# A selective-scan stage on one Trainium2 core: the gated norm's elementwise work moved from GpSimd to VectorE and ScalarE

## The chip, the cores and the metric

The kernel runs on one core of a Trainium2 chip. The metric is the device time of one execution in microseconds (us); each figure is the median of several executions. The five engines are TensorE (PE in the profile; PEld is its weight load), VectorE (DVE), ScalarE (ACT), GpSimd (POOL) and SyncE (SP). Each takes its own instructions in order, and they wait for each other on semaphores.

## The reference

Two transformer-like blocks over 256 tokens of width 1024, all in fp32. The change lies in the first block's state-space branch, its scan and gated group norm:

```python
def gated_group_rms_norm(y, z, w, groups):
    g = y.astype(jnp.float32) * jax.nn.silu(z.astype(jnp.float32))
    gs = g.reshape(*g.shape[:-1], groups, -1)
    gs = gs * lax.rsqrt(jnp.mean(jnp.square(gs), axis=-1, keepdims=True) + EPS)
    return (gs.reshape(g.shape) * w.astype(jnp.float32)).astype(y.dtype)

# in ssd_scan, for each chunk:
    decay = jnp.exp(jnp.where(causal, seg, -jnp.inf))
    cb = jnp.einsum('bign,bjgn->bgij', C_c, B_c)
    y_intra = jnp.einsum('bgij,bghij,bjghp->bighp', cb, decay, x_c)

# in ssd_branch:
    y = ssd_scan(xs, dt, A, Bm, Cm)
    y = y + xs.astype(jnp.float32) * d_skip.astype(jnp.float32)[:, None]
    return gated_group_rms_norm(y, z, norm_w, SSM_GROUPS)

# in first_block:
    mixed = (jax.nn.sigmoid(gate_a) * (y_a @ w_branch_gm[l])
             + jax.nn.sigmoid(gate_b) * (y_b @ w_branch_ssm[l]))
```

There are 32 heads of 64 channels in 8 groups. The kernel works on pairs of heads (16 turns), and a group is two pairs, or two blocks of 128 channels by 256 tokens.

## The kernel before

**Weights and their two parts.** All dense products run on weights cut into panels of 128 x 2048 fp32. A panel is loaded by SyncE into one of four slots of `raw`. For each half (128 x 1024) ScalarE makes the high part `w_hi` (L1300, a rounding copy) and VectorE the low part `w_lo = raw - w_hi` (L1861). TensorE multiplies low and high parts with the operand's high and low parts (L890 to L893, 24 matmuls a half). `w_hi` and `w_lo` hold two panels each, so a half is split (`split_half(q + SPLIT, half)`, SPLIT = 2) after TensorE has used the same half two panels before:

```python
                    if sl < DEEP:
                        need(act, half_used, 2 * (q - SPLIT) + half + 1)
```

VectorE's `w_lo` waits in turn for ScalarE's `w_hi` (`panel_hi`).

**The scan's turns.** Sixteen turns n (`PAIRS`), one pair of heads each. Into them are put 24 halves of other panels (gate_a, gate_b and branch_gm), two in an even turn and one in an odd one (`fill_halves`). Every engine has its own hand-written order over the turns:

- TensorE, even turn: scores C B^T of a group and the transposes of its inputs (L1096 to L1103), two halves, and from turn 4 the mean of squares of group (n - 4)/2 (L1126, `group_sums`), which waits for `y_added`. Odd turn: one half, and the outputs of both pairs (L1117, L1118), which wait for the decayed scores (`m_done`) and the skips.
- ScalarE: exponentials of two pairs' decays (L1644, `decays`) at an even turn; at an odd one the gaps of the running sums for the next two pairs (L1581, `decay_gaps`), once their rows have landed; the high parts of the halves; evictions of gate_a and gate_b from PSUM through Tanh (L1528), which free banks that TensorE fills next; in turn 11 the logs and roots of four groups' variances (`y_roots`); from turn 13 the high parts of the outputs (L1658, `y_hi`).
- VectorE: skips (L2373), causal mask (L2358), tokens times dt (L2365), decayed scores (L2351), low parts of the halves, variances (L2380), norms (L2386), the gate products (L2402) and, behind a few panels, a modulation panel (L2191, two big instructions and a small add, L2197).
- GpSimd: the rows of running sums spread over all partitions by DMA (L620, `rows_in`), each after the exponential that frees its slot; and per block gating (L600) and squares (L604), per group the sum of its two squares (L609), from turn 13 the low parts of the outputs (L614, `y_lo`); once a copy of `c_row` (L644).

TensorE's loop, which the change leaves as it is:

```python
            for n in range(PAIRS):
                if n == 8:
                    pe.wait_ge(S["silu_done"], SSM_GROUPS)
                if n % 2 == 0:
                    scores_and_tokens(n // 2)
                for q, half in fill_halves(n):
                    plan_half(q, half, YA if DENSE[q][0] == "branch_gm" else H)
                if n % 2 == 0 and n >= 4:
                    group_sums((n - 4) // 2)
                if n % 2:
                    head_outputs(n - 1)
                    head_outputs(n)
```

**After the turns** come eight panels of branch_ssm (two groups of outputs, four panels deep), each pair of which needs the normed outputs of two more groups (`y_lo`); the sums of groups 6 and 7 stand behind the second and third of these panels.

## Time and profile before

| what | value |
| --- | --- |
| median of 3 runs | 1501.1 us (1500.8 to 1502.56) |
| the profiled execution | 1504.72 us |
| its span in the profile | 1503.0 us |
| mean granted TensorE clock | 0.996 |
| TensorE matmul busy | 1467.3 us, 98% |
| VectorE busy | 1104.3 us, 73% |
| ScalarE busy | 835.0 us, 56% |
| GpSimd busy | 189.2 us, 13% |

The profiled execution took 1.7 us more than its span, and 3.6 us more than the median. Matmuls overlap, so a busy TensorE may still start them at less than full rate. Times in the rows are counted from the span's start. The scan's turns lie from about 224 to 321 us, branch_ssm behind them to about 370 us.

### The profile page before, as it was taken

How to read it: one execution, taken by the hardware profiler on the slowest of the kernel's cores; microseconds unless marked ns; L12 is line 12 of the kernel's file. 1: busy time of each engine (PE TensorE's matmuls, PEld its weight loads, DVE VectorE, ACT ScalarE, POOL GpSimd, SP SyncE). 2: the span in 40 equal slices, each digit the busy share in tenths (PEclk: the TensorE clock that was granted, in tenths of full speed). 3: DMA queues.
4: the chain of work that ended last, by engine and by line, in shares of the span. 5: the costliest groups of instructions: out<-in, count | busy, mean ns of one | idle time of the engine just before them, and what ended most of it. 6: DMA issues, size and time to landing. Idle time of an engine off the chain costs nothing.

```text
span 1503.0 us, 25468 instructions
## 1 busy us (share of the span) xinstructions
PE 1467.3 (98%) x10189; PEld 1357.3 (90%) x10189; DVE 1104.3 (73%) x1463; ACT 835.0 (56%) x1144; POOL 189.2 (13%) x169
## 2 busy tenths in 40 slices
PE   8999999999999999999999989999999999999997
PEld 7999998999988899888998978889988898988887
DVE  7788897887987757666596687665876558886654
ACT  5655566655655446555464566544655444665533
POOL 0030003562000010000130030001300013030001
PEclk9999999999999999999999999999999999999998
DMA  8967656644555755555554444555454554445551
GB/s 326 372 223 281 233 212 240 220 160 169 202 193 196 272 179 194 193 181 189 193 175 162 145 164 169 194 196 185 180 186 182 192 196 141 169 169 194 195 181 73
DMA packets 43400, 295.93 MB, mean 197 GB/s; under 512 B 5052, under 2 KB 7228, under 8 KB 8750
## 3 DMA queue, kind: packets, MB, share of 16 engines
q1 hardware_dynamic: 40574, 280.24, 51.6%
q0 software_dynamic: 2736, 14.41, 2.7%
q8 instruction: 66, 1.08, 0.3%
q14 instruction: 24, 0.20, 0.0%
HBM read 291.44 MB, written 3.19 MB: 196 GB/s over the span
## 4 chain that ended last, share of the span: by engine, by line
PE 79%; DVE 12%; ACT 4%; issue 2%; DMA 1%; POOL 1%; ACTq 0%; SPq 0%; DVEq 0%; POOLq 0%
PE banks L706 27%; PE banks L708 14%; PE banks L721 5%; PE banks L724 5%; PE banks L723 5%; PE banks L890 4%; PE banks L893 4%; PE banks L892 4%; DVE deep_lo L1861 4%; DVE w_lo L1861 1%; PE banks L908 1%; PE banks L909 1%; PE banks L910 1%; DMA rows<-cum_rows 1%; ACT deep_hi L1300 1%
## 5 line engine op out<-in xcount | busy, mean ns | idle before, releaser
L1861 DVE TENSOR_TENSOR deep_lo<-raw,deep_hi 128x1024 fp32r<-128x1024 f32 x386 | 462.0, 1246 | 107.4 <-ACT deep_hi L1300 103.6
L706 PE MATMUL banks<-H,deep_hi 128*128 128x512 f32 x1504 | 523.4, 393 | 5.9 <-DVE deep_lo L1861 4.4
L1300 ACT ACTIVATE deep_hi<-raw 128x1024 fp32r<-128x1024 f32 x386 | 381.4, 1048 | 139.9 <-DMA raw<-in_panels 133.8
L708 PE MATMUL banks<-H,deep_lo 128*128 128x256 f32 x1504 | 420.9, 280 | 0.0
L706 PEld LDWEIGHTS banks<-H,deep_hi 128*128 128x128 f32 x1504 | 282.5, 188 | 71.1 <-DVE deep_lo L1861 7.0
L708 PEld LDWEIGHTS banks<-H,deep_lo 128*128 128x128 f32 x1504 | 282.4, 188 | 0.0
L1861 DVE TENSOR_TENSOR w_lo<-raw,w_hi 128x1024 fp32r<-128x1024 f32 x104 | 137.4, 1333 | 49.8 <-ACT w_hi L1300 49.6
L706 PE MATMUL banks<-HH,deep_hi 128*128 128x512 f32 x480 | 166.6, 392 | 0.0
L1300 ACT ACTIVATE w_hi<-raw 128x1024 fp32r<-128x1024 f32 x104 | 109.1, 1057 | 72.6 <-PE banks L893 59.2
L890 PE MATMUL banks<-H,w_lo 128*128 128x256 f32 x512 | 146.3, 286 | 1.6 <-ACT gate_a L1528 1.6
L893 PE MATMUL banks<-H,w_hi 128*128 128x256 f32 x512 | 144.4, 282 | 0.0
L892 PE MATMUL banks<-H,w_hi 128*128 128x256 f32 x512 | 144.4, 282 | 0.0
L723 PE MATMUL banks<-HH,deep_hi 128*128 128x256 f32 x480 | 134.4, 280 | 0.0
L724 PE MATMUL banks<-HH,deep_hi 128*128 128x256 f32 x480 | 134.4, 280 | 0.0
L721 PE MATMUL banks<-HH,deep_lo 128*128 128x256 f32 x480 | 134.4, 280 | 0.0
L708 PE MATMUL banks<-HH,deep_lo 128*128 128x256 f32 x480 | 134.3, 280 | 0.0
L1905 DVE TENSOR_TENSOR ev<-banks,ev 128x1024 f32<-128x1024 f32 x47 | 57.5, 1223 | 70.2 <-ACT ev L1336 70.2
L706 PEld LDWEIGHTS banks<-HH,deep_hi 128*128 128x128 f32 x480 | 90.2, 188 | 19.8
L1336 ACT ACTIVATE ev<-banks 128x1024 f32<-128x1024 f32 x47 | 48.1, 1023 | 100.7 <-PE banks L708 100.7
L890 PEld LDWEIGHTS banks<-H,w_lo 128*128 128x128 f32 x512 | 97.3, 190 | 2.5 <-ACT gate_a L1528 1.8
L892 PEld LDWEIGHTS banks<-H,w_hi 128*128 128x128 f32 x512 | 97.3, 190 | 0.1
L893 PEld LDWEIGHTS banks<-H,w_hi 128*128 128x128 f32 x512 | 97.3, 190 | 0.0
(366 smaller groups left out, 2847.6 us busy)
## 6 DMA issues: line engine op xcount, KB each, us to landing
raw<-in_panels SPq DMA_DIRECT2D x265, 1024.0 KB, 4.8
rows<-cum_rows POOLq DMA_DIRECT2D x16, 384.0 KB, 4.4
late_w<-in_panels POOLq DMA_DIRECT2D x4, 1024.0 KB, 6.4
bias_rows<-rev POOLq DMA_DIRECT2D x1, 2048.0 KB, 8.4
XS<-in_x_t SPq DMA_DIRECT2D x4, 256.0 KB, 4.9
near<-bias_rows POOLq DMA_DIRECT2D x8, 128.0 KB, 2.4
out_t<-XS SPq DMA_DIRECT2D x4, 256.0 KB, 2.6
ws<-in_ws_t POOLq DMA_DIRECT2D x1, 512.0 KB, 11.0
```

Source lines behind the costliest of these rows:

```text
L706: pe.matmul(bank, high(place)[:, at:at + P], operand[:, kk, :, :].rearrange("p a t -> p (a t)"), start=starts and c == chunks[0], stop=False)
L708: return pe.matmul(bank[:, 0:T], low(place)[:, at:at + P], operand[:, kk, 0, :], start=False, stop=stops and c == chunks[-1])
L721: pe.matmul(acc, low(place)[:, at:at + P], operand[:, kk, 0, :], start=starts and c == chunks[0], stop=False)
L723: pe.matmul(acc, high(place)[:, at:at + P], operand[:, kk, 1, :], start=False, stop=False)
L724: return pe.matmul(acc, high(place)[:, at:at + P], operand[:, kk, 0, :], start=False, stop=stops and c == chunks[-1])
L890: pe.matmul(acc, low(q)[:, at:at + P], operand[:, k, 0, :], start=p == 0 and c == 0 and b % 2 == 0, stop=False)
L892: pe.matmul(acc, high(q)[:, at:at + P], operand[:, k, 1, :], start=False, stop=False)
L893: last = pe.matmul(acc, high(q)[:, at:at + P], operand[:, k, 0, :], start=False, stop=p == panels - 1 and c == 3 and b % 2 == 1)
L1300: act.activation(high(sl)[:, w], raw[:, r, w], ACT.Copy).then_inc(panel_hi, 1)
L1336: act.activation(to, banks[:, BANKS * G:BANKS * G + BANKS, T:2 * T], ACT.Copy).then_inc(S["rest_kept"], 1)
L1861: vec.tensor_tensor(low(sl)[:, w], raw[:, r, w], high(sl)[:, w], ALU.subtract).then_inc(panel_lo, 1)
L1905: vec.tensor_tensor(to, group_banks(G), to, ALU.add).then_inc(taken, 1)
```

## The change

GpSimd keeps the rows' transfers and the copy of `c_row` in the scan, and loses all arithmetic of the norm. VectorE gates a whole group at once (`gated`, 128 x 512) and adds the squares (`squares_added`), both at the end of an even turn, and makes the low parts of the outputs (`y_lo`). ScalarE squares a group at once (`squared`) at the end of an odd turn. On ScalarE the odd turn's half now stands ahead of the two gap groups.

```diff
--- before.py
+++ after.py
@@ -170,6 +170,7 @@
 FILL = AT["gate_a", 0, 0]
 ROW_SLOTS = 2
 HIDDEN_BEHIND = (0, 1, 3, 4)
+LOW_BEHIND = (0, 1, 2, 4, 5)
 
 
 def fill_halves(n):
@@ -595,25 +596,6 @@
             pool.wait_ge(S["bs_split"], 1)
 
 
-            def gating(m):
-                pool.wait_ge(S["y_skip"], m + 1)
-                pool.tensor_tensor(xbc[:, m, :], xbc[:, m, :], z_t[:, m, :], ALU.mult).then_inc(S["y_gated"], 1)
-                pool.wait_ge(S["y_gated"], m + 1)
-                if m >= 4:
-                    pool.wait_ge(S["y_sums"], m // 2 - 1)
-                pool.tensor_tensor(sq[:, m % 4, :], xbc[:, m, :], xbc[:, m, :], ALU.mult).then_inc(S["y_sq"], 1)
-
-            def squares_added(g):
-                at = 2 * (g % 2)
-                pool.wait_ge(S["y_sq"], 2 * (g + 1))
-                pool.tensor_tensor(sq[:, at, :], sq[:, at, :], sq[:, at + 1, :], ALU.add).then_inc(S["y_added"], 1)
-
-            def y_lo(g):
-                two = slice(2 * g, 2 * g + 2)
-                pool.wait_ge(S["y_hi"], g + 1)
-                pool.tensor_tensor(YB[:, two, 1, :], xbc[:, two, :], YB[:, two, 0, :], ALU.subtract)\
-                    .then_inc(S["y_lo"], 1)
-
             def rows_in(n):
 
                 pair = cum_rows[2 * n:2 * n + 2, :].rearrange("(o h) t -> o (h t)", o=1)
@@ -629,27 +611,15 @@
             diagonal = causal.rearrange("p (a i) -> p a i", i=P)[:, 0:3:2, :]
             pool.affine_select(out=diagonal, in_=diagonal, compare_op=ALU.is_ge, fill=0.0, base=0,
                                pattern=[[0, 2], [1, P]], channel_multiplier=-1).then_inc(S["causal_set"], 1)
-            for n in range(PAIRS):
-                if n >= 2 and n % 2 == 0:
-                    gating(n - 2)
-                if n + ROW_SLOTS < PAIRS:
-                    pool.wait_ge(S["exp_done"], n + 1)
-                    rows_in(n + ROW_SLOTS)
-                if n >= 2 and n % 2:
-                    gating(n - 2)
-                    squares_added((n - 3) // 2)
-                if n == 7:
+            for n in range(0, PAIRS, 2):
+                for r in range(2):
+                    if n + r + ROW_SLOTS < PAIRS:
+                        pool.wait_ge(S["exp_done"], n + r + 1)
+                        rows_in(n + r + ROW_SLOTS)
+                if n == 6:
                     pool.wait_ge(S["c_rowed"], 1)
                     pool.wait_ge(S["cb_done"], 4)
                     pool.tensor_copy(c_late, c_row[:, :]).then_inc(S["c_moved"], 1)
-                if n >= 13:
-                    y_lo(n - 13)
-            gating(PAIRS - 2)
-            gating(PAIRS - 1)
-            y_lo(3)
-            squares_added(SSM_GROUPS - 1)
-            for g in range(4, SSM_GROUPS):
-                y_lo(g)
 
             pool.wait_ge(half_used, 2 * FIRST_PANEL[INDEX["out"]])
             row = HEADS * BIAS_COLS - 1
@@ -1653,6 +1623,13 @@
                 act.activation(st[:, at:at + count, :], st[:, at:at + count, :], ACT.Exp, scale=-0.5)\
                     .then_inc(S["y_root"], count)
 
+            def squared(g):
+                at = 2 * (g % 2)
+                act.wait_ge(S["y_gated"], g + 1)
+                if g >= 2:
+                    act.wait_ge(S["y_sums"], g - 1)
+                act.activation(sq[:, at:at + 2, :], xbc[:, 2 * g:2 * g + 2, :], ACT.Square).then_inc(S["y_sq"], 1)
+
             def y_hi(g):
                 act.wait_ge(S["y_f"], 2 * (g + 1))
                 act.activation(YB[:, 2 * g:2 * g + 2, 0, :], xbc[:, 2 * g:2 * g + 2, :], ACT.Copy).then_inc(S["y_hi"], 1)
@@ -1662,9 +1639,6 @@
                 if n % 2 == 0:
                     decays(n)
                     decays(n + 1)
-                elif n + 1 < PAIRS:
-                    decay_gaps(n + 1)
-                    decay_gaps(n + 2)
                 for q, half in fill_halves(n):
                     name, g, p = DENSE[q]
                     ends = p == 1 and half == 1 and name in ("gate_a", "gate_b")
@@ -1677,6 +1651,11 @@
                     split_half(q + SPLIT, half)
                     if ends:
                         evict(gate, ACT.Tanh, name, g, 1, 0.5)
+                if n % 2 and n + 1 < PAIRS:
+                    decay_gaps(n + 1)
+                    decay_gaps(n + 2)
+                if n % 2 and n >= 3:
+                    squared((n - 3) // 2)
                 if n == 11:
                     y_roots(0, 4)
                 if n >= 13:
@@ -1688,6 +1667,8 @@
                 n = q - AT["branch_ssm", 0, 0]
                 for half in range(2):
                     split_half(q + SPLIT, half)
+                if n == 0:
+                    squared(SSM_GROUPS - 1)
                 for half in range(2):
                     if p == 3:
                         view = MX[:, BANKS * g + 2 * half:BANKS * g + 2 * half + 2, 0, :]
@@ -2373,6 +2354,22 @@
                 vec.scalar_tensor_tensor(xbc[:, m, :], xbc[:, m, :], cols[:, at:at + 1], banks[:, output_bank(m), 0:T],
                                          ALU.mult, ALU.add).then_inc(S["y_skip"], 1)
 
+            def gated(g):
+                two = slice(2 * g, 2 * g + 2)
+                vec.wait_ge(S["y_skip"], 2 * (g + 1))
+                vec.tensor_tensor(xbc[:, two, :], xbc[:, two, :], z_t[:, two, :], ALU.mult).then_inc(S["y_gated"], 1)
+
+            def squares_added(g):
+                at = 2 * (g % 2)
+                vec.wait_ge(S["y_sq"], g + 1)
+                vec.tensor_tensor(sq[:, at, :], sq[:, at, :], sq[:, at + 1, :], ALU.add).then_inc(S["y_added"], 1)
+
+            def y_lo(g):
+                two = slice(2 * g, 2 * g + 2)
+                vec.wait_ge(S["y_hi"], g + 1)
+                vec.tensor_tensor(YB[:, two, 1, :], xbc[:, two, :], YB[:, two, 0, :], ALU.subtract)\
+                    .then_inc(S["y_lo"], 1)
+
             def y_variance(g):
                 vec.wait_ge(S["y_sums"], g + 1)
                 if g >= 4:
@@ -2446,10 +2443,19 @@
                         mod_behind(q + SPLIT)
                     if ends:
                         gate_times(g, 1)
+                if n >= 2 and n % 2 == 0:
+                    gated((n - 2) // 2)
+                if n >= 4 and n % 2 == 0:
+                    squares_added((n - 4) // 2)
+                if n >= 14:
+                    y_lo(n - 14)
                 if n >= 12:
                     y_normed(n - 12)
             skip(PAIRS - 2)
             skip(PAIRS - 1)
+            gated(SSM_GROUPS - 1)
+            squares_added(SSM_GROUPS - 2)
+            y_lo(2)
             for q in range(AT["branch_ssm", 0, 0], len(DENSE)):
                 name, g, p = DENSE[q]
                 n = q - AT["branch_ssm", 0, 0]
@@ -2460,6 +2466,10 @@
                         mixed(g, half)
                     else:
                         split_half(q + SPLIT, half)
+                if n == 0:
+                    squares_added(SSM_GROUPS - 1)
+                if n in LOW_BEHIND:
+                    y_lo(3 + LOW_BEHIND.index(n))
                 if n in HIDDEN_BEHIND:
                     y_normed(4 + HIDDEN_BEHIND.index(n))
                 if p == 3:
```

How the instructions move is shown at three places. Line numbers are each file's own; those of the changed kernel are lower by up to 30.

VectorE, turn 4, before. In order: skips of pairs 2 and 3, mask, tokens times dt, decayed scores, `w_lo` of the first half, decayed scores, `w_lo` of the second half, and then turn 5's variance.

```order
L2373 SCALAR_TENSOR_TENSOR xbc<-xbc,cols,banks 128x256 [waits y_done] x2
L2358 TENSOR_TENSOR cb<-banks,part 128x384 [waits m_done,cb_done]
L2365 TENSOR_TENSOR XS<-banks,dtv 128x256 [waits y_done,xt_done]
L2365 TENSOR_TENSOR XS<-banks,dtv 128x256
L2351 TENSOR_TENSOR ev<-ev,cb 128x768 [waits cb_copied,exp_done]
L1861 TENSOR_TENSOR w_lo<-raw,w_hi 128x1024 [waits panel_hi]
L2351 TENSOR_TENSOR ev<-ev,cb 128x768 [waits cb_copied,exp_done]
L1861 TENSOR_TENSOR w_lo<-raw,w_hi 128x1024 [waits panel_hi]
L2380 TENSOR_SCALAR st<-banks 128x256 [waits y_sums]
```

The same turn in the changed kernel:

```order
L2332 TENSOR_TENSOR ev<-ev,cb 128x768 [waits cb_copied,exp_done]
L1842 TENSOR_TENSOR w_lo<-raw,w_hi 128x1024 [waits panel_hi]
L2360 TENSOR_TENSOR xbc<-xbc,z_t 128x512 [waits y_skip]
L2365 TENSOR_TENSOR XS<-XS 128x256 [waits y_sq]
L2377 TENSOR_SCALAR st<-banks 128x256 [waits y_sums]
```

The gating of group 1 (`xbc<-xbc,z_t`) and the sum of squares of group 0 (`XS<-XS`) stand behind the turn's second `w_lo`. This sum of squares is the one that TensorE's group sum of turn 4 waits for.

ScalarE, turn 3 and the start of turn 4, before: gaps of pair 4 and of pair 5, then `w_hi` of the turn's half, then both exponentials.

```order
L1581 ACTIVATE rows<-rows,dtv 128x256 [waits rows_landed_0]
L1581 ACTIVATE rows<-rows,dtv 128x128
L1581 ACTIVATE rows<-rows,dtv 128x256
L1581 ACTIVATE rows<-rows,dtv 128x128
L1581 ACTIVATE rows<-rows,dtv 128x256 [waits rows_landed_1]
L1581 ACTIVATE rows<-rows,dtv 128x128
L1581 ACTIVATE rows<-rows,dtv 128x256
L1581 ACTIVATE rows<-rows,dtv 128x128
L1300 ACTIVATE w_hi<-raw 128x1024 [waits half_used]
L1644 ACTIVATE ev<-rows 128x768 [waits y_done,decay_gaps] x2
```

In the changed kernel:

```order
L1270 ACTIVATE w_hi<-raw 128x1024 [waits half_used]
L1551 ACTIVATE rows<-rows,dtv 128x256 [waits rows_landed_0]
L1551 ACTIVATE rows<-rows,dtv 128x128
L1551 ACTIVATE rows<-rows,dtv 128x256
L1551 ACTIVATE rows<-rows,dtv 128x128
L1551 ACTIVATE rows<-rows,dtv 128x256 [waits rows_landed_1]
L1551 ACTIVATE rows<-rows,dtv 128x128
L1551 ACTIVATE rows<-rows,dtv 128x256
L1551 ACTIVATE rows<-rows,dtv 128x128
L1631 ACTIVATE XS<-xbc 128x2x256 [waits y_gated]
L1614 ACTIVATE ev<-rows 128x768 [waits y_done,decay_gaps] x2
```

`w_hi` has moved ahead of the eight gap instructions, and the square of group 0 stands between them and the exponentials.

GpSimd from the end of turn 1, before:

```order
L620 DMA rows<-cum_rows 128x768 [waits exp_done] x2
L600 TENSOR_TENSOR xbc<-xbc,z_t 128x256 [waits y_skip]
L604 TENSOR_TENSOR XS<-xbc 128x256 [waits y_gated]
L620 DMA rows<-cum_rows 128x768 [waits exp_done] x2
L600 TENSOR_TENSOR xbc<-xbc,z_t 128x256 [waits y_skip]
L604 TENSOR_TENSOR XS<-xbc 128x256 [waits y_gated]
L609 TENSOR_TENSOR XS<-XS 128x256 [waits y_sq]
```

In the changed kernel, from its first two rows to the first instruction behind the scan:

```order
L602 DMA rows<-cum_rows 128x768 [waits cum_stored]
L602 DMA rows<-cum_rows 128x768
L609 MEMSET part 128x384
L612 AFFINE_SELECT part<-part 128x2x128 [waits causal_clear]
L602 DMA rows<-cum_rows 128x768 [waits exp_done] x8
L622 COPY xbc<-c_row 128x1024 [waits cb_done,c_rowed]
L602 DMA rows<-cum_rows 128x768 [waits exp_done] x6
L628 DMA near<-bias_rows 128x256 [waits half_used]
```

The transfers wait for the exponentials alone; no instruction that waits for VectorE stands between them.

## Rows read from the trace of the kernel before

**Rows 1.** Page, part 1: busy us (share of the span) xinstructions of each engine.

```profile
PE 1467.3 (98%) x10189; PEld 1357.3 (90%) x10189; DVE 1104.3 (73%) x1463; ACT 835.0 (56%) x1144; POOL 189.2 (13%) x169
```

**Rows 2.** Waits of PE, 215:400 us. Columns: us in total, times, longest us.

```profile
PE banks L1117 <- DVE ev L2351: 2.8, 4, 1.3
...
PE banks L890 <- ACT gate_a L1528: 1.6, 1, 1.6
...
PE banks L890 <- ACT gate_b L1528: 1.2, 1, 1.2
...
PE banks L1126 <- DVE st L2380: 1.0, 1, 1.0
...
PE banks L890 <- DVE xbc L2373: 0.9, 1, 0.9
```

**Rows 3.** Timeline of PE, 291.6:304 us. Columns: start us, us, engine, line, operation, out<-in.

```profile
291.83 0.59 PE L1126 MATMUL banks<-XS,gmean_w 128*128 128x256 f32 x2
...
295.20 0.66 PE L1117 MATMUL banks<-ev,XS 128*64 128x256 f32 x4
...
297.81 0.36 PE L890 MATMUL banks<-YA,w_lo 128*128 128x256 f32 x1
...
303.53 0.59 PE L1126 MATMUL banks<-XS,gmean_w 128*128 128x256 f32 x2
```

**Rows 4.** Timeline of ACT, 280:350 us.

```profile
292.09 1.06 ACT L1300 ACTIVATE w_hi<-raw 128x1024 fp32r<-128x1024 f32 x1 [0.41 <-PE banks L893]
...
295.79 2.88 ACT L1581 ACTIVATE rows<-rows,dtv 128x256 f32<-128x256 f32 x8 [2.65 <-DMA rows<-cum_rows]
...
299.65 1.28 ACT L1650 ACT_TABLE_LOAD   x1
...
303.06 1.56 ACT L1644 ACTIVATE ev<-rows 128x768 f32<-128x768 f32 x2
...
344.63 1.06 ACT L1300 ACTIVATE w_hi<-raw 128x1024 fp32r<-128x1024 f32 x1 [0.78 <-PE banks L893]
```

**Rows 5.** Timeline of DVE, 260:350 us.

```profile
267.49 2.13 DVE L1861 TENSOR_TENSOR w_lo<-raw,w_hi 128x1024 fp32r<-128x1024 f32 x1
...
272.50 2.05 DVE L2191 SCALAR_TENSOR_TENSOR raw<-raw,c_row 128x1024 f32<-128x1024 f32 x1
...
345.72 1.23 DVE L1861 TENSOR_TENSOR w_lo<-raw,w_hi 128x1024 fp32r<-128x1024 f32 x1 [0.60 <-ACT w_hi L1300]
```

**Rows 6.** Groups by form of DVE, 225:375 us: busy us, mean ns | idle before.

```profile
L1861 DVE TENSOR_TENSOR w_lo<-raw,w_hi 128x1024 fp32r<-128x1024 f32 x36 | 52.5, 1466 | 24.4 <-ACT w_hi L1300 24.3
...
L2351 DVE TENSOR_TENSOR ev<-ev,cb 128x768 f32<-128x768 f32 x16 | 17.2, 1079 | 3.3 <-ACT ev L1644 3.3
...
L2365 DVE TENSOR_TENSOR XS<-banks,dtv 128x256 f32<-128x256 f32 x16 | 6.0, 414 | 0.0
...
L2412 DVE TENSOR_TENSOR ev<-ev,gate_a 128x512 f32<-128x512 f32 x4 | 2.8, 692 | 0.1
```

**Rows 7.** Groups by form of ACT, 225:375 us.

```profile
L1658 ACT ACTIVATE YB<-xbc 128x512 fp32r<-128x512 f32 x8 | 5.0, 628 | 16.1 <-DVE xbc L2386 16.1
```

**Rows 8.** Chain of waits, 215:400 us. Columns: start us, us, what.

```profile
250.19 2.30 DVE raw L2191 x4
```

**Rows 9.** Timeline of POOL, 260:350 us.

```profile
268.60 1.49 POOL L604 TENSOR_TENSOR XS<-xbc 128x256 f32<-128x256 f32 x1
```

**Rows 10.** Windows: stretch, us, busy (x) of PE PEld DVE ACT POOL, PEclk, DMA, GB/s.

```profile
75.00:85.00 10.00, 10.00 (x75) 10.00 (x75) 9.59 (x8) 3.10 (x4) 9.84 (x6) 0.83 0.66 220
...
80.00:82.00 2.00, 2.00 (x11) 2.00 (x11) 2.00 (x2) 0.00 (x0) 2.00 (x2) 0.50 0.38 86
...
1492.50:1495.00 2.50, 0.34 (x2) 0.00 (x0) 2.20 (x7) 0.83 (x2) 0.00 (x0) 1.00 0.00 0
...
1495.00:1497.00 2.00, 0.00 (x0) 0.00 (x0) 2.00 (x7) 1.27 (x3) 0.00 (x0) 0.58 0.00 0
```

**Rows 11.** Timeline of PE, 869:873 us.

```profile
871.87 0.70 PE L806 MATMUL banks<-part,mean_w 128*128 128x256 f32 x2 [2.51 <-DVE part L1956]
```

## The prediction

> **What bounds the kernel now.** I read the engines' busy shares first [rows 1]: TensorE is busy 98% of the span, VectorE 73%, ScalarE 56%, GpSimd 13%. So only what makes TensorE wait counts. Next, TensorE's waits between 215 and 400 us, the stretch that holds the scan [rows 2]: for decayed scores 2.8 us, for two gate evictions 1.6 and 1.2, for a variance 1.0, for a skip 0.9. That is 7.5 us. About 0.6 of the first is the scan's very first score, whose making the change leaves alone, so at most 6.9 us can be won. Last, TensorE's own timeline of one undisturbed pair of turns [rows 3]. It starts with a group sum at 291.83. Then come the odd turn's half, the outputs at 295.20, scores and transposes, two halves from 297.81, and the next group sum at 303.53: a period of 11.7 us with no idle before the sum. One half takes (303.53 - 297.81)/2 = 2.86 us.
>
> **What the change puts in that sum's way.** Group sum (n-4)/2 stands on TensorE behind the two halves of even turn n and ahead of turn n+1's half. It waits for `y_added`. GpSimd gave that in odd turn n-1, a whole pair's work earlier. Now VectorE gives it in turn n itself, behind its last `w_lo` of that turn. That `w_lo` needs ScalarE's `w_hi`, and `w_hi` waits (`half_used`) until TensorE has used the half two panels earlier, which is the very half in front of the sum. So each sum must wait a full round trip. All of TensorE's later halves and outputs queue behind it, and VectorE's and ScalarE's next waits are on those halves, so the loss isn't hidden.
>
> *The round trip.* Counted from where the sum would start: `w_hi` starts 0.26 later (292.09 against 291.83) [rows 3, 4]. `w_lo` starts 1.09 after `w_hi` (345.72 against 344.63) and takes 1.23, of which I count 1.15 before the next instruction [rows 4, 5]. Gating two blocks is a 128x512 tensor_tensor, priced by the 692 ns one, about 0.65 in a queue; adding squares is 128x256, priced by the 414 ns one [rows 6]. With 0.05 to cross to TensorE: 0.26 + 1.09 + 1.15 + 0.65 + 0.40 + 0.05 = **3.6 us**. Bounds are 3.2 (the last two overlap more) and 4.0.
>
> *Whether ScalarE and VectorE are ready by then.* Time 0 is the sum. The odd half ends at 3.3; `w_hi`, now ahead of the gaps, ends at 4.5; the eight gap instructions (2.88) end at 7.4; the square (0.63, by the 128x512 copy) at 8.0; two exponentials (1.56) at 9.5 [rows 3, 4, 7]. The next `w_hi` ends at 10.5, `w_lo` at 11.7, the second score product at 12.6 (I take 0.95; its mean of 1.08 has GpSimd's slowing in it) [rows 6]. The last `w_lo` can't start before 11.7 + 0.26 + 1.09 = 13.05. So a plain pair loses 3.6 and no more. The rows of `cum` have landed long before, since GpSimd now issues them right behind the exponentials. That takes away ScalarE's wait for them (2.65 in this pair) [rows 4], which lay off TensorE's path except where a gate eviction stood behind it.
>
> *Two pairs lose more.* In turn 6 a modulation panel (2.3 us for its two big instructions, 2.5 with the small add) stands between the second score product and the last `w_lo` [rows 8]: 12.6 + 2.5 + 1.15 + 0.65 + 0.40 + 0.05 = 17.35, less 11.7 makes 5.6. GpSimd's copy of `c_row` also falls here. One such instruction took 2.05 beside it, against half of 2.3 [rows 5]. Two that lose as much make 1.8, none 0; I take 1.4, one wholly and one half beside it. That is **7.0**. In turn 12 the logs and roots stand ahead of the exponentials (299.65 to 303.06, 3.4 us) [rows 4] and two gate products of 128x512, 0.69 each [rows 6], stand among VectorE's work. Exponentials end at 12.9, `w_hi` at 13.9 and 14.9, and VectorE, one piece after another from the first score product (13.1), ends at about 18.9: **7.2**. Turns 4, 8, 10 and 14 are plain: 4 x 3.6 = 14.4. At the end, the last low part stands behind `w_lo` of the sixth branch panel: 0.3 + 1.09 + 1.15 + 0.65 = 3.2 against one half of 2.86, **0.4**. Sum of new waits: **29.0 us**, bounds 25 (3.2 for every plain trip, nothing for the copy and the last part) and 32.
>
> *What is given back.* Decayed scores 2.2 of 2.8: VectorE reaches both products well ahead of the outputs. First gate eviction 0.95 of 1.6: one `w_hi` is taken from in front of it. Second 1.2: it would end at 10.1, TensorE wants it at 8.8 + 1.4 = 10.2, so between 0 and 1.2. Variance 1.0 and skip 0.9: GpSimd's slowing of VectorE is gone. Together **6.3** [rows 2].
>
> *VectorE's own account.* While GpSimd computes, both get slower: a `w_lo` took 2.13 where 1.23 is its own time, and GpSimd's square of the same moment 1.49 [rows 5, 9]. In the scan's stretch `w_lo` alone loses 36 x (1466 - 1230) ns = 8.5 us, and score products and norms lose too. VectorE takes on 8 x 0.69 + 8 x 0.41 + 8 x 0.69 = 14.3 us, so it is at most 6 us busier, and it sat idle 24.4 us there waiting for `w_hi` [rows 6]. Neither side enters the sum. The Trainium skill, page SBUF — State Buffer, section "SBUF: two separate sides", says that VectorE and GpSimd share a port pair as an exclusive lock and the loser fully blocks; the trace agrees (2.13 against 1.23). By that rule alone, moving the work would be free and only the 6.3 would count.
>
> **The clock.** Granted 1.00 in all of the scan's stretch. It was at the lower level (0.50, 1.2 GHz) in a stretch where TensorE started 11 matmuls in 2 us, against 17 at the full spacing (24 in 2.86 us). That fall lasted 3.4 us (a mean of 0.83 over 10 us), which at this rate costs 3.4 x (1 - 11/17), some 1.2 us; spacing that doubled would cost 1.7. I take 1.5 for each. At the kernel's end it fell some 2.5 us after the last matmul, yet it held through an idle of 2.51 us in mid-kernel [rows 10, 11]. Six idle stretches of 3.6 to 7.2 us are longer than either. I take falls behind both long ones and half of the short ones: 4 x 1.5 = **6 us**, bounds 0 and 9. The Trainium skill, page TensorE: Matmul & The Clock Gate, section "What's actually happening", says that "the default state is throttled, and activity releases the throttle"; by it every one of the six would end at 1.2 GHz, the 9.
>
> **Sum.** 29.0 - 6.3 + 6 = 28.7 us. The profiled execution took 1504.7 (span 1503.0), which would give 1533.4; the median of the runs is 1501.1, which gives **1530 us**.
>
> **Rivals.**
> (a) *The clock holds.* For: it held over 2.51 us. Against: the fall at the end. 29.0 - 6.3 gives 1524. Chance 0.28.
> (b) *ScalarE's queue becomes the bound in every pair.* A rows transfer that lands late, or squares ahead of the exponentials, would push the score products behind 12.6. It decides from 0.5 us of delay on, the distance to 13.05. With 1 us more in six pairs and six falls of the clock: 1501.1 + 29.0 + 6 + 9 - 6.3 = 1539. Chance 0.15.
> (c) *The round trip stays off the path, and the kernel is faster.* This is so if VectorE gives the sum of squares ahead of the turn's `w_lo`, within TensorE's two halves (5.7 us). Then only the returns stay, and the port argument holds: 1501.1 - 6.3 = 1495. Against it stands VectorE's order, where the sum of squares comes behind both halves of its turn. Chance 0.05.
> (d) *The change does not move the wait*: the sums' adds come in time for half of the turns and gains equal losses, 1501. Nothing in the order differs between the turns that would do so. Chance 0.02.
> My forecast (both long waits and some short ones lower the clock) has 0.50.
>
> **Numbers.** The measurement tells about 0.2% (3 us) from no change. The range takes in (a) and the forecast with their bounds ((a) at its lowest is 1501.1 + 25 - 6.9 = 1519) and reaches to (b)'s middle: 1518 to 1540. Faster 0.05, same 0.02, slower 0.93.
>
> **What would show it.** Right: six waits of TensorE for VectorE's `XS` add, four near 3.6 us and those of turns 6 and 12 near 7; GpSimd almost idle in the scan; `w_lo` at 1.23 there; waits for gate_b, skip and variance gone; granted clock below 1.00 in some stretches. Wrong: no such waits (then the order on VectorE isn't what binds), or a first wait longer than 5 us in a plain turn (then (b)).

## The result, and the profile after

The changed kernel takes **1533.7 us** (median of 4 runs, 1531.4 to 1535.8) against 1501.8 us (4 runs, 1500.8 to 1504.8): a ratio of 1.0208, interval [1.019, 1.0226]. It is slower by 32 us. The profiled execution took 1535.8 us, its span is 1534.0 us, 31.0 more than the span before.

The busy shares of the changed kernel (page, part 1), against [rows 1]:

```profile
PE 1477.8 (96%) x10189; PEld 1367.9 (89%) x10189; DVE 1103.4 (72%) x1487; ACT 839.2 (55%) x1152; POOL 134.0 (9%) x121
```

TensorE has the same 10,189 matmuls and is busy 10.5 us longer with them. VectorE has 24 instructions more and is no busier. GpSimd lost 55 us of work. None of this is the loss itself; for that, TensorE's waits between 215 and 430 us (us in total, times, longest), against [rows 2]:

```profile
PE banks L1096 <- DVE XS L2365: 26.1, 6, 6.7
PE banks L860 <- ACT gate_a L1498: 1.0, 1, 1.0
PE banks L1087 <- DVE ev L2332: 0.6, 1, 0.6
PE banks L860 <- DVE YB L2370: 0.2, 1, 0.2
```

TensorE's mean-of-squares sums of a group (L1096, the "group sums") wait six times for VectorE's sum of squares (L2365), 26.1 us in all. The waits for gate_b, the variance and the skip are gone, and of the waits for decayed scores only the first is left. So 7.5 us of old waits became 1.6, and 26.3 us of new ones came: +20.4 us. With the 10.5 us of longer busy time that is 30.9 of the 31.0 us.

Three timelines show one plain round trip, that of turn 4 (start, duration, engine, line, tiles). TensorE:

```profile
252.29 0.28 PE L863 MATMUL banks<-H,w_hi 128*128 128x256 f32 x1
255.91 0.70 PE L1096 MATMUL banks<-XS,gmean_w 128*128 128x256 f32 x2 [3.34 <-DVE XS L2365]
```

ScalarE:

```profile
252.60 1.06 ACT L1270 ACTIVATE w_hi<-raw 128x1024 fp32r<-128x1024 f32 x1 [0.80 <-PE banks L863]
```

VectorE:

```profile
253.69 1.23 DVE L1842 TENSOR_TENSOR w_lo<-raw,w_hi 128x1024 fp32r<-128x1024 f32 x1
254.84 0.68 DVE L2360 TENSOR_TENSOR xbc<-xbc,z_t 128x512 f32<-128x512 f32 x1
255.44 0.42 DVE L2365 TENSOR_TENSOR XS<-XS 128x256 f32<-128x256 f32 x1
```

TensorE's last matmul ends at 252.57. That frees the half for ScalarE's `w_hi` (252.60). VectorE follows with `w_lo`, the gating (L2360) and the add (L2365), and TensorE goes on at 255.91. Each engine waits for the one before it, with nothing beside it.

The clock over two of the six waits and one stretch between (windows: stretch, us, busy (x) of PE PEld DVE ACT POOL, granted PE clock, DMA share, GB/s):

```profile
240.00:252.00 12.00, 12.00 (x104) 11.47 (x104) 11.29 (x18) 9.42 (x17) 1.08 (x2) 1.00 0.87 322
252.00:256.00 4.00, 0.66 (x6) 0.46 (x5) 3.86 (x5) 1.54 (x2) 0.00 (x0) 1.00 0.87 328
256.00:258.00 2.00, 2.00 (x11) 1.95 (x12) 0.43 (x1) 0.00 (x0) 0.00 (x0) 0.69 0.74 291
258.00:260.00 2.00, 2.00 (x11) 2.00 (x11) 0.00 (x0) 0.00 (x0) 0.00 (x0) 0.50 0.54 225
260.00:264.00 4.00, 4.00 (x36) 3.47 (x35) 1.84 (x3) 2.93 (x7) 0.00 (x0) 0.98 0.02 4
...
269.00:274.00 5.00, 0.39 (x4) 0.19 (x2) 4.97 (x8) 1.06 (x1) 0.00 (x0) 0.98 0.88 289
274.00:280.00 6.00, 4.67 (x20) 4.49 (x21) 1.70 (x4) 0.60 (x1) 0.00 (x0) 0.50 0.54 194
280.00:282.00 2.00, 2.00 (x18) 1.73 (x19) 0.00 (x0) 0.69 (x1) 0.00 (x0) 0.84 0.00 0
```

The clock is at its full 2.4 GHz through the short wait and falls to 1.2 GHz behind it. There TensorE starts 11 matmuls in 2 us, where it starts 17 in the same time at the full clock (104 in 12 us). At the long wait the fall begins earlier, 0.2 us before 274 (5 x 0.02/0.5), while TensorE is still idle: its group sum starts at 275.33. The fall behind the short wait lasts 3.4 us (2 x 0.31/0.5 + 2 + 4 x 0.02/0.5), the one at the long wait 6.8 us (5 x 0.02/0.5 + 6 + 2 x 0.16/0.5). All six waits have such a fall; over 215 to 430 us the granted clock is 0.94, which is what four falls of 3.4 us and two of 6.8 make (27.2 x 0.5 / 215 = 0.06).

VectorE's groups by form between 225 and 405 us, against [rows 6] (busy, mean ns | idle before):

```profile
L1842 DVE TENSOR_TENSOR w_lo<-raw,w_hi 128x1024 fp32r<-128x1024 f32 x36 | 44.6, 1245 | 44.0 <-ACT w_hi L1270 43.5
L2332 DVE TENSOR_TENSOR ev<-ev,cb 128x768 f32<-128x768 f32 x16 | 15.2, 953 | 10.3 <-ACT ev L1614 10.3
```

With GpSimd's arithmetic gone, the same 36 `w_lo` take 1245 ns each, 7.9 us less in all, and the score products 953 ns.

### The profile page after: what moved, and what is told of

Same layout as the page of the kernel before. It is cut to its first block, busy times and chain, and to the rows that moved or that the text cites. A ratio compares the mean times of both kernels' runs of the same rounds, so it can differ in the third digit from the quotient of the medians.

```text
span 1534.0 us, 25446 instructions
## 1 busy us (share of the span) xinstructions
PE 1477.8 (96%) x10189; PEld 1367.9 (89%) x10189; DVE 1103.4 (72%) x1487; ACT 839.2 (55%) x1152; POOL 134.0 (9%) x121
## 4 chain that ended last, share of the span: by engine, by line
PE 82%; DVE 11%; ACT 4%; issue 1%; DMA 1%; POOL 0%; ACTq 0%; SPq 0%; DVEq 0%; POOLq 0%
PE banks L676 27%; PE banks L678 14%; PE banks L860 5%; PE banks L863 5%; PE banks L862 5%; PE banks L691 5%; PE banks L693 5%; PE banks L694 5%; DVE deep_lo L1842 3%; PE banks L878 1%; PE banks L879 1%; PE banks L880 1%; ACT deep_hi L1270 1%; PE banks L763 1%; PE banks L764 1%
## 5 line engine op out<-in xcount | busy, mean ns | idle before, releaser
L1842 DVE TENSOR_TENSOR deep_lo<-raw,deep_hi 128x1024 fp32r<-128x1024 f32 x386 | 461.9, 1246 | 107.6 <-ACT deep_hi L1270 103.9
L1842 DVE TENSOR_TENSOR w_lo<-raw,w_hi 128x1024 fp32r<-128x1024 f32 x104 | 129.5, 1255 | 69.6 <-ACT w_hi L1270 68.9
L863 PE MATMUL banks<-H,w_hi 128*128 128x256 f32 x512 | 146.3, 286 | 0.0
L862 PE MATMUL banks<-H,w_hi 128*128 128x256 f32 x512 | 146.3, 286 | 0.0
L862 PEld LDWEIGHTS banks<-H,w_hi 128*128 128x128 f32 x512 | 99.6, 195 | 0.2
L863 PEld LDWEIGHTS banks<-H,w_hi 128*128 128x128 f32 x512 | 99.4, 194 | 0.0
## 6 DMA issues: line engine op xcount, KB each, us to landing
ws<-in_ws_t POOLq DMA_DIRECT2D x1, 512.0 KB, 10.8
```

Source lines behind the costliest of these rows:

```text
L862: pe.matmul(acc, high(q)[:, at:at + P], operand[:, k, 1, :], start=False, stop=False)
L863: last = pe.matmul(acc, high(q)[:, at:at + P], operand[:, k, 0, :], start=False, stop=p == panels - 1 and c == 3 and b % 2 == 1)
L1842: vec.tensor_tensor(low(sl)[:, w], raw[:, r, w], high(sl)[:, w], ALU.subtract).then_inc(panel_lo, 1)
```

## The experiments

Two theories had to be told apart. **Place**: the loss is the round trip that the late sum of squares puts in front of six group sums, plus the clock's falls behind these waits. **Engine**: the loss comes from VectorE and ScalarE doing GpSimd's work, or from their fuller queues. A third question is what gave time back.

Times are medians, ratios are to the kernel before on the same chip (its medians there were 1501.9, 1502.6 and 1503.9 us).

### All six sums of squares early

```diff
@@ VectorE, turn n, behind tokens_times_dt (and no longer at the turn's end)
+                if n in (4, 6, 8, 10, 12, 14):
+                    squares_added((n - 4) // 2)
...
-                if n >= 4 and n % 2 == 0:
-                    squares_added((n - 4) // 2)
```

> VectorE adds the squares ahead of the turn's decayed scores instead of behind its last w_lo; all else as in the changed kernel. Theory (the sum of squares comes a round trip too late, and the clock falls because TensorE idles there): all six waits for it go, the granted clock stays at 1.00, and only what was given back is left, 1.5 us of scan waits: some 5 to 7 us under the kernel before, about 1495. Rival (VectorE and ScalarE have become too full with the work of GpSimd): other waits of TensorE take the place of the six, for the decayed scores above all, and the time stays over 1505.

Measured: **1497.3 us**, ratio 0.9969 [0.9958, 0.9979], 36 us less than the change. One instruction of 0.41 us in each of six turns was moved on its own engine. VectorE's timeline in turn 4:

```profile
246.12 0.74 DVE L2346 TENSOR_TENSOR XS<-banks,dtv 128x256 f32<-128x256 f32 x2
246.78 0.41 DVE L2365 TENSOR_TENSOR XS<-XS 128x256 f32<-128x256 f32 x1
```

and TensorE's, where the group sum follows the last matmul at once:

```profile
248.26 0.28 PE L863 MATMUL banks<-H,w_hi 128*128 128x256 f32 x1
248.37 0.59 PE L1096 MATMUL banks<-XS,gmean_w 128*128 128x256 f32 x2
```

The sum of squares ends 1.2 us before it is wanted. The waits between 215 and 430 us:

```profile
PE banks L860 <- DVE YB L2370: 1.2, 2, 1.0
PE banks L860 <- ACT gate_a L1498: 1.0, 1, 1.0
...
PE banks L1087 <- DVE ev L2332: 0.6, 1, 0.6
```

All six are gone. This is the theory of place: the same engines do the same work.

### The waits filled with useless matmuls

TensorE runs 27, 48, 27, 27, 54 and 27 matmuls of an identity into the unused half of a bank where it would wait (they add work and change no output). From turn 6 on they first wait for the earlier variance to be read.

```diff
                 if n % 2 == 0 and n >= 4:
+                    if n > 4:
+                        pe.wait_ge(S["y_var"], (n - 4) // 2)
+                    for _ in range({4: 27, 6: 48, 8: 27, 10: 27, 12: 54, 14: 27}[n]):
+                        pe.matmul(banks[:, 3, T:2 * T], ident_r[:, :], ident_r[:, :].unsqueeze(1).to_broadcast([P, 2, P]),
+                                  start=True, stop=True)
                     group_sums((n - 4) // 2)
```

> The changed kernel with 27, 48, 27, 27, 54 and 27 matmuls of no use on TensorE ahead of the six group sums, nearly as long as the waits there. Theory (part of the loss is the clock): the waits shrink to under 0.5 us each but the sums start no later, the granted clock stays at 1.00 in the scan, and the time falls by the 10 us that TensorE's busy time grew, to about 1523. Rival (the waits are all of it, and the clock's falls cost nothing on the path): the time stays within 2 us of the changed kernel's 1533.7.

Measured: **1523.9 us**, ratio 1.014 [1.0123, 1.0158]: 9.8 us less than the change, for 210 matmuls more. The stretch from 215 to 430 us:

```profile
215.00:430.00 215.00, 211.50 (x1744) 203.90 (x1743) 160.02 (x244) 127.29 (x204) 15.93 (x26) 1.00 0.51 182
```

The granted clock is 1.00 where the change has 0.94, and the waits for `XS` sum to 0.6 us. The round trips are still there, hidden behind matmuls that do nothing, so what the falls cost stands alone: about 10 us. The two profiles give it fall by fall. From one group sum to the next, the filled version is 1.5 us shorter behind each short wait (17.87 against 19.42 us behind the first) and 2.35 behind each long one (15.35 against 17.71 behind turn 6's), 10.8 us for the six.

### Four early, two late

```diff
+                if n in (4, 8, 10, 14):
+                    squares_added((n - 4) // 2)
...
-                if n >= 4 and n % 2 == 0:
+                if n in (6, 12):
                     squares_added((n - 4) // 2)
```

> The sum of squares is early in the plain turns 4, 8, 10 and 14 and left late in turns 6 and 12. Theory (each late sum costs its own wait and its own fall of the clock): two waits of 5.9 and 6.7 us stay, with two falls of the clock of 6.8 us each that cost about 2.7 us each: 1495 + 12.6 + 5.4 = 1513. Rival (the late sums cost less when they are few, as the slack of the turns between takes them up): under 1508.

Measured: **1514.1 us**, ratio 1.0075 [1.006, 1.0091]. TensorE's waits:

```profile
PE banks L1096 <- DVE XS L2365: 12.7, 2, 6.8
```

The two long waits cost 16.8 us over the version without any (1514.1 - 1497.3): 12.7 of waiting, the rest the clock. The four plain ones are then worth 19.6 us (1533.7 - 1514.1): 13.5 of waiting and about 6 of clock. In this version the two long waits sum to 12.7 us, and in the changed kernel to 12.6 (26.1 less 13.5), and each has its fall of 6.8 us: a late sum costs the same whether its neighbours are late or not.

### GpSimd adds the squares again

Only `squares_added` goes back to GpSimd, at the start of the even turn ahead of its transfers; gating and low parts stay on VectorE, squares on ScalarE.

```diff
@@ GpSimd
             for n in range(0, PAIRS, 2):
+                if n >= 4:
+                    squares_added((n - 4) // 2)
                 for r in range(2):
...
+            squares_added(SSM_GROUPS - 2)
+            squares_added(SSM_GROUPS - 1)
```

> GpSimd adds the squares, ahead of its transfers of the same turn; gating, squares and low parts stay off it. Theory (only the place of the add matters, not its engine): no wait of TensorE for it, 1495 to 1497, the same as with VectorE's early add within 2 us; one w_lo or score product per pair may be slowed by GpSimd's add by up to 0.9 us with nothing waiting for it. Rival (any arithmetic left on GpSimd slows VectorE on the path): 3 us or more over the early add on VectorE.

Measured: **1496.5 us**, ratio 0.9967 [0.9955, 0.9979], the same as with VectorE adding early. It is the place of the add that counts, whichever of these two engines makes it.

### ScalarE's order alone, taken out and put in

First the early version with the gaps ahead of the odd half again, then the kernel before with the half ahead of the gaps. The second one's edit (the first is its reverse):

```diff
@@ ScalarE, turn n
-                elif n + 1 < PAIRS:
-                    decay_gaps(n + 1)
-                    decay_gaps(n + 2)
                 for q, half in fill_halves(n):
...
+                if n % 2 and n + 1 < PAIRS:
+                    decay_gaps(n + 1)
+                    decay_gaps(n + 2)
```

> The kernel with all six sums of squares added early (e1), with ScalarE's other edit undone: the decay gaps stand ahead of the odd turn's panel half again, as in the kernel before. Theory (the returned waits for gate_a, the low parts and VectorE's parts come partly from the half standing ahead of the gaps): the waits for gate_a grow from 1.0 back towards 1.6, and each odd turn's half is evicted about 3 us later where it comes ready early, so 1498 to 1500 us against e1's 1497.3. Rival 1 (the order on ScalarE is worth nothing, the half comes ready after the gaps would be done anyway): 1497.3 plus or minus 1. Rival 2 (the new order delays the decay gaps and with them the exponentials, so that undoing it gains): 1495 to 1496.

Measured: **1497.4 us**, ratio 0.9975 [0.9964, 0.9986]. The wait for gate_a went back to 1.5 us as the theory said, but the time stayed at that of the early version (ratio 0.9969 there, and the intervals overlap). The first rival holds: here the order is worth nothing that can be measured.

> The kernel before with one part of the change alone: ScalarE takes the odd turn's panel half ahead of its decay gaps. Theory (most of what came back in the change came from GpSimd no longer holding VectorE's port and from its transfers leaving sooner): 1501 to 1502 us, the waits for gate_a 1.0 instead of 1.6, the others as before. Rival (ScalarE's order is what gave the time back): 1497 to 1499 us.

Measured: **1498.4 us**, ratio 0.9973 [0.9962, 0.9984]. My theory missed: this order alone gives the kernel before 4 us. Its waits in the scan:

```profile
PE banks L1117 <- DVE ev L2351: 1.1, 2, 0.7
PE banks L890 <- DVE xbc L2373: 1.0, 1, 1.0
PE banks L890 <- ACT gate_a L1528: 0.9, 1, 0.9
PE banks L1126 <- DVE st L2380: 0.9, 1, 0.9
```

The wait for gate_b is gone, and 1.7 of the 2.8 us for decayed scores.

### GpSimd's order alone

The kernel before, with both pairs' row transfers at the start of the even turn; GpSimd keeps all its arithmetic.

```diff
@@ GpSimd, turn n
+                if n % 2 == 0:
+                    for r in range(2):
+                        if n + r + ROW_SLOTS < PAIRS:
+                            pool.wait_ge(S["exp_done"], n + r + 1)
+                            rows_in(n + r + ROW_SLOTS)
                 if n >= 2 and n % 2 == 0:
                     gating(n - 2)
-                if n + ROW_SLOTS < PAIRS:
-                    pool.wait_ge(S["exp_done"], n + 1)
-                    rows_in(n + ROW_SLOTS)
```

> The kernel before with one part of the change alone: on GpSimd the row transfers of both pairs are issued at the start of the even turn, ahead of the gating, squares and sums, which it keeps. Theory (the wait for the decayed scores, 2.8 us in all, comes from rows issued behind GpSimd's gating): 2.2 of it goes, so about 1499.5 to 1500 us; the waits for gate_b, variance and skip stay or grow by some tenths, since the gating now stands behind the waits for the exponentials. Rival 1 (that wait came from VectorE being slowed by the shared port): 1501 to 1502 us, the wait stays at 2.8. Rival 2 (the gating held back behind the exponentials brings waits of TensorE for the sums of squares): over 1503 us.

Measured: **1497.8 us**, ratio 0.9965 [0.9954, 0.9976], a gain larger than the theory's. Its waits in the scan:

```profile
PE banks L892 <- ACT gate_a L1530: 1.5, 1, 1.5
...
PE banks L1128 <- DVE st L2382: 0.9, 1, 0.9
PE banks L1119 <- DVE ev L2353: 0.6, 1, 0.6
```

2.2 us of the wait for decayed scores went, as expected, but gate_b and the skip went too. The timelines ahead of the eviction of gate_b that TensorE waited for tell why. Before, GpSimd:

```profile
277.83 0.74 POOL L600 TENSOR_TENSOR xbc<-xbc,z_t 128x256 f32<-128x256 f32 x1 [4.36 <-DVE xbc L2373]
...
279.20 1.11 POOL L620 DMA_DIRECT2D rows<-cum_rows  x2
```

and ScalarE:

```profile
284.47 2.88 ACT L1581 ACTIVATE rows<-rows,dtv 128x256 f32<-128x256 f32 x8 [4.56 <-DMA rows<-cum_rows]
287.26 1.04 ACT L1300 ACTIVATE w_hi<-raw 128x1024 fp32r<-128x1024 f32 x1
288.21 1.56 ACT L1644 ACTIVATE ev<-rows 128x768 f32<-128x768 f32 x2
289.67 0.57 ACT L1528 ACTIVATE gate_b<-banks 128x512 f32<-128x512 f32 x1
```

The same instructions of ScalarE with the rows first:

```profile
278.04 1.48 ACT L1583 ACTIVATE rows<-rows,dtv 128x256 f32<-128x256 f32 x4
280.00 1.49 ACT L1583 ACTIVATE rows<-rows,dtv 128x256 f32<-128x256 f32 x4 [0.48 <-DMA rows<-cum_rows]
281.40 1.04 ACT L1302 ACTIVATE w_hi<-raw 128x1024 fp32r<-128x1024 f32 x1
282.34 1.56 ACT L1646 ACTIVATE ev<-rows 128x768 f32<-128x768 f32 x2
284.61 0.60 ACT L1530 ACTIVATE gate_b<-banks 128x512 f32<-128x512 f32 x1 [0.70 <-PE banks L895]
```

Before, GpSimd issued the transfers behind a gating that had waited 4.36 us for VectorE, and ScalarE sat 4.56 us waiting for the rows, with a half, the exponentials and the eviction of gate_b queued behind; TensorE waited 1.2 us for that eviction. With the rows early ScalarE waits 0.48 us for them, and the eviction waits only for TensorE. From 225 to 330 us ScalarE's waits for rows sum to 19.8 us before, 3.4 with the rows first and 0.8 with ScalarE's order of the last section. So late transfers on GpSimd, gaps behind them on ScalarE and everything behind the gaps are one chain, and either order breaks it.

### Both orders, GpSimd keeping its arithmetic

The last two edits together.

> The kernel before with both edits of order (GpSimd's row transfers at the start of the even turn, ScalarE's odd panel half ahead of its decay gaps), while GpSimd keeps all of its arithmetic. Each of the two alone gave 4 to 5 us. Theory (the two free the same chain, rows issued late, so decay gaps late, so the panel half behind them late): they don't add up, 1497 to 1498 us, and the stretch of the scan lasts about 104 us from its first decayed product to its last group sum, as with either. That is also what the new division of work gives with its sums placed early, so that the division itself is worth nothing within 1 us. Rival (they are two separate gains): about 1493 us.

Measured: **1500.5 us**, ratio 0.9979 [0.9968, 0.9989]. They don't add up, as I expected, but 1497 to 1498 was too low: measured between the landmarks given below, the two together are even 2.5 and 1.4 us behind either alone (one profile each). One wait is new, in turn 14, behind a longer `w_lo`, and the wait of 1.0 us for a skip, gone with GpSimd's order alone, is there again. TensorE's waits, then VectorE's and GpSimd's timelines there:

```profile
PE banks L1119 <- DVE ev L2353: 2.6, 3, 1.6
```

```profile
308.99 2.30 DVE L1863 TENSOR_TENSOR w_lo<-raw,w_hi 128x1024 fp32r<-128x1024 f32 x1
311.22 1.47 DVE L2353 TENSOR_TENSOR ev<-ev,cb 128x768 f32<-128x768 f32 x1
```

```profile
308.83 1.39 POOL L614 TENSOR_TENSOR YB<-xbc,YB 128x512 fp32r<-128x512 f32 x1 [0.64 <-ACT YB L1660]
310.18 1.70 POOL L600 TENSOR_TENSOR xbc<-xbc,z_t 128x256 f32<-128x256 f32 x1
```

GpSimd's low part and gating fall beside VectorE's `w_lo` and score product, which take 2.30 and 1.47 us instead of 1.2 and 0.95, and TensorE waits 1.6 us for the second.

### The first two low parts early as well

The early version, with `y_lo(n - 14)` of turns 14 and 15 moved ahead of the halves' low parts.

```diff
@@ VectorE, turn n
+                if n >= 14:
+                    y_lo(n - 14)
                 for q, half in fill_halves(n):
...
                     gated((n - 2) // 2)
-                if n >= 14:
-                    y_lo(n - 14)
```

> The version e1 (sums of squares added early) with VectorE's first two low parts of the outputs also moved earlier, ahead of the panel halves' low parts of turns 14 and 15. In e1 TensorE waits 1.2 us for those two (1.0 and 0.2). Theory (place alone counts): that wait goes and nothing new comes, 1496.0 to 1496.5 us against e1's 1497.3. Rival (the panel half's low part behind it is now late by up to 0.6 us each, or the decay product behind it): no gain, 1497 to 1498 us.

> The version e7 once more, unchanged, on the same chip as e9, to compare the two: theory, 1495 to 1496.5 us, 1 to 2 us less than e9, since its waits in the scan are 2.2 us where the versions with GpSimd's arithmetic keep about 3.0. Rival (the 1495.0 of e7 was chance): 1497 to 1498 us, no difference from e9.

Measured: **1495.0 us**, ratio 0.996 [0.9946, 0.9974], and the second time, on the chip of the last experiment, **1494.9 us**, ratio 0.9946 [0.9931, 0.996]. This is the fastest version, 39 us below the change. I had expected 1496.0 to 1496.5, and 1 to 2 us less than the version with both orders. Its wait for low parts is 0.2 us where the early version has 1.2, and by the medians it is 5.6 us under the version with both orders on the same chip; the two intervals don't touch. By the next section's landmarks 3.4 of these are the kernel's.

### A difference that is not the kernel's

The two executions profiled of this last version took 1495.1 and 1498.5 us, though the program is the same. A window near the start, the first one's:

```profile
16.00:20.00 4.00, 4.00 (x26) 3.31 (x26) 3.52 (x7) 3.35 (x8) 0.00 (x0) 1.00 0.92 360
```

and the second one's:

```profile
16.00:20.00 4.00, 4.00 (x11) 2.76 (x11) 3.50 (x7) 3.24 (x7) 0.00 (x0) 1.00 0.95 363
```

In the second, TensorE starts 11 matmuls instead of 26 in the same 4 us, and its clock falls once near 80 us (granted 0.79 from 76 to 84 us, 1.00 in the first). It comes to the first decayed product 3.2 us later (230.5 against 227.3, first starts of that line's matmuls). Both starts occur with several kernels here, so spans of single profiles compare badly within 4 us. Medians of 6 or 12 runs carry some of it too. The twelve runs with both orders lie at 1497.0 to 1497.9 (four) and 1499.3 to 1501.9 (eight), the six of the fastest version on that chip at 1494.0 to 1495.6 (four) and 1498.0 to 1498.5 (two). The lowest differ by 3.1 us and the highest by 3.4, so part of the medians' 5.6 seems to be only how often each kernel met either start. What is safe is a stretch between two landmarks. From the first start of the decayed products to the last start of the group sums it is 110.0 us before, 140.6 after (both with the slower start), 104.1 with the sums early, 105.0 with ScalarE's order, 103.9 with GpSimd's, 106.4 with both, and 103.0 in both profiles of the fastest version, 3.4 less than with both orders.

## Why the prediction was right, and where it was off

**What binds: right.** The sum of squares behind the turn's last `w_lo` makes each group sum wait a round trip, in exactly the six turns named, and moving that one add undoes it (1497.3 us).

**The plain round trip: close.** I had 3.6 us; TensorE was idle 3.34, 3.34, 3.40 and 3.40. The trip itself is about 3.5: without the wait the sum would have started 0.12 behind the last matmul's start (252.41), and it started at 255.91. The idle time in the trace begins when that matmul has drained, 0.16 us later, and the 0.16 counts as busy.

**The long ones: slightly high.** Turn 6 waited 5.94 us (7.0 predicted), turn 12 waited 6.69 us (7.2). In turn 6 the copy of `c_row` was the step that missed. I had it slow two instructions of VectorE by 1.4 us. It took 1.05 us itself and fell on the turn's first `w_lo`, which took 1.98 us instead of 1.23, while the modulation panel's two instructions ran undisturbed at 1.2. VectorE has no idle from that `w_lo` to the sum of squares, so the copy cost 0.75 us there, half of what I took:

```profile
267.87 1.98 DVE L1842 TENSOR_TENSOR w_lo<-raw,w_hi 128x1024 fp32r<-128x1024 f32 x1 [0.73 <-ACT w_hi L1270]
269.77 0.95 DVE L2332 TENSOR_TENSOR ev<-ev,cb 128x768 f32<-128x768 f32 x1
270.64 1.21 DVE L2172 SCALAR_TENSOR_TENSOR raw<-raw,c_row 128x1024 f32<-128x1024 f32 x1
```

All new waits together: 26.3 us measured, 29.0 predicted, within the bounds of 25 and 32.

**Given back: size right, cause half right.** 5.9 us of waits went where I had 6.3: decayed scores 2.2, gate_a 0.6 (0.95 predicted), gate_b 1.2, variance 1.0, skip 0.9. But I put variance and skip down to GpSimd's slowing of VectorE. With GpSimd's arithmetic kept and only its transfers moved, the skip's wait went too; it stayed (1.0) with ScalarE's order alone and with both orders, so the arithmetic doesn't decide it alone, and what does is open. The variance's wait stayed at 0.9 in all three versions that keep the arithmetic, and fits my reading.

**The clock: the term that was mis-sized.** I took 4 falls of 1.5 us, 6 us, with a bound of 9. All six waits brought a fall. The price of 1.5 was right for the four short ones; at the long waits the fall lasted 6.8 us instead of 3.4 and cost 2.35. So the number of falls (four instead of six) and the size of two of them were wrong. The filled version puts the cost at 9.8 us, above my bound; TensorE's busy time grew by 10.5 us, of which six times 0.16 is the drain. The Trainium skill, page TensorE: Matmul & The Clock Gate, section "What's actually happening", has it that "the default state is throttled, and activity releases the throttle"; taken strictly, that gives a fall for each of the six, and the trace agrees (the granted clock reads 0.50 at each). Taken so it would also give one at every wait of 2.51 us, where seven of the twelve profiles show none. I gave it too little weight because the clock had held through 2.51 us [rows 11]. My 29.0 of waits counted from where the sums would start, so it compares with 26.3 and six times 0.16, which is 27.3: 1.7 us too high. The clock was 3.8 us too low. That the sum of 28.7 stood close to the 31.9 us between the medians is partly luck, as these two errors cancel in part.

**Rivals.** (a) the clock holds: false in the trace. (b) ScalarE's queue binds: no; the plain waits are no longer than the trip. (c) was the right account of what the change would be with the sums early: 1495 was given there, and 1497.3 was measured. (d) some turns escape the wait: no, all six have it. By the Trainium skill, page SBUF — State Buffer, section "SBUF: two separate sides", VectorE and GpSimd share a port pair that one of them locks for itself. The runs agree that VectorE is faster without GpSimd's arithmetic (1466 to 1245 ns per `w_lo`), but the new division of work at its best is only 1 to 2 us ahead of GpSimd doing all of it with one order changed by the landmarks (103.0 against 103.9 and 105.0). The medians differ by 3 us (1495.0 against 1497.8 and 1498.4), but the lowest runs by 0.2 and 1.3 (1494.4 against 1494.6 and 1495.7).

**Open.** With the sums early the landmarks are 5.9 us closer than before, while the listed waits between them account for 4.7. Where the other 1.2 us lies was not tried.

## What to carry to other kernels

When work moves to another engine, ask behind which instruction it lands, and trace that instruction back: if it waits for the work just ahead of the consumer, every later consumer pays a full round trip, here 3.5 us for an add of 0.41. Put such a step ahead of the engine's next long dependent piece; it then costs its own duration and nothing else. And look at the order of transfers and evictions in the queues before moving work at all: one change of order on either of two engines gave 4 to 5 us by the medians and 5.0 and 6.1 us between the landmarks, where the best version with all the moved arithmetic gave 7.0.

## What the runs showed of the hardware that I had not expected

A wait of 3.34 us of TensorE was enough to bring its clock from 2.4 to 1.2 GHz, four times out of four for waits of 3.34 to 3.40, and the fall came behind the wait, when the matmuls had begun again. At the two long waits it came while TensorE was still idle, some 1.5 and 1.7 us before the group sum. Filling the six waits with useless matmuls was worth 9.8 us. A wait of 2.51 us in mid-kernel left the clock at 1.00 in the kernel before [rows 11], but in the profile with the sums early the same wait, which ends at 862.6 us, comes with a fall:

```profile
860.00:880.00 20.00, 16.85 (x94) 14.71 (x94) 17.54 (x32) 9.87 (x18) 0.41 (x1) 0.91 0.40 152
```

Of the twelve profiles five have a fall at this wait. So one wait of this length says little about the next. And the start of the program is not the same in every execution: TensorE started 11 or 26 matmuls in the same 4 us near its beginning, and everything behind came over 3 us later.
